# S5's four outputs moved from retention's tiles 4 to 7 into tiles 2 to 5

### What does this kernel compute?

```python
def _ab_mixer(h, pos, ...):
    z = (h @ w_in).astype(F32)
    u, q, k, v, g = jnp.split(z, cuts, axis=-1)
    y_s5, s_re, s_im = _s5(u, ...)
    q = _rotary(q...); k = _rotary(k...) * (RET_DK ** -0.5)
    o, ret_new = _retention(q, k, v, ret0)
    o = o * lax.rsqrt(jnp.mean(o * o, axis=-1, keepdims=True) + NORM_EPS)
    y_ret = jax.nn.silu(g) * o.reshape(bsz, l, RET_WIDTH)
    y = jnp.concatenate([y_s5, y_ret], axis=-1).astype(h.dtype) @ w_out

def _s5(u, ...):
    bu = einsum('blgh,gph->blgp', ug, bb)      # complex: re and im
    s = lax.associative_scan(...)              # diagonal complex recurrence over time
    y = Re(C s) + d_skip * ug
    y = jax.nn.gelu(y.reshape(bsz, l, S5_WIDTH))
    out = y * jax.nn.sigmoid(y @ glu_w + glu_b)

def _retention(q, k, v, s0):                   # per chunk of 128 tokens
    scores = einsum('bihd,bjhd->bhij', qc, kc) * decay
    o = einsum('bhij,bjhe->bihe', scores, vc) + einsum('bihd,bhde->bihe', qc * q_dec, s)
    s = chunk_dec * s + einsum('bjhd,bjhe->bhde', kc * k_dec, vc)
```

### Which lines change?

Outputs go into tiles 2 to 5, so that tiles 2 and 3 have an input and an output, and tiles 6 and 7 have neither. On each engine the output now stands earlier in its tile: on TensorE before the tile's output matmuls, on ScalarE ahead of the tile's squares, on VectorE at the head of the tile. `s5_free_pe` makes every user of banks 6 and 7 wait for the user before it, and two waits protect `bt`.

```diff
--- before.py
+++ after.py
@@ -1052,6 +1052,22 @@
 
 
 
+
+S5_V, S5_Y = {0: 0, 1: 1, 2: 2, 3: 3}, {2: 0, 3: 1, 4: 2, 5: 3}
+
+
+def s5_free_pe(K, seg, t, kind):
+
+    order = [(tt, k) for tt in range(8) for k, at in (("y", S5_Y), ("v", S5_V)) if tt in at]
+    n = order.index((t, kind))
+    if n > 0:
+        tt, k = order[n - 1]
+        if k == "v":
+            K.pe.wait_ge(K.S["s_rot"], seg, S5_V[tt])
+        else:
+            K.pe.wait_ge(K.S["s_skip"], seg, S5_Y[tt], 1)
+
+
 def s5_v_pe(K, seg, ft):
 
     S, L = K.S, K.L
@@ -1062,9 +1078,8 @@
     if ft == 0 and seg == 0:
         K.pe.wait_ge(S["s_it"], 1, 1)
         K.pe.wait_ge(S["s_it"], "k", 3, 1)
-    if ft > 0:
-        K.pe.wait_ge(S["s_rot"], seg, ft - 1)
-    elif seg > 0:
+    s5_free_pe(K, seg, ft, "v")
+    if ft == 0 and seg > 0:
         K.pe.wait_ge(S["m_ln"], seg, 0, len(spans(seg)) - 1)
     for pl in range(4):
         j = 4 * ft + pl
@@ -1095,6 +1110,8 @@
     tt(L.tq[0], bre, ce, M, 0)
     tt(L.tq[1], bim, se, M, 1)
     V.wait_ge(S["s_tt"], seg, ft, 1)
+    if ft in S5_Y:
+        V.wait_ge(S["s_gelu"], seg, S5_Y[ft], 1)
     tt(L.bt[0], L.tq[0], L.tq[1], A, 2)
     V.wait_ge(S["s_tt"], seg, ft, 2)
     tt(L.tq[0], bim, ce, M, 3)
@@ -1147,9 +1164,7 @@
     if ft == 0:
         K.pe.wait_ge(K.D["t_in"], seg, 7 if seg == 0 else "sE")
         K.pe.wait_ge(S["s_keep"], "col0", seg, 1)
-        K.pe.wait_ge(S["s_rot"], seg, 3)
-    else:
-        K.pe.wait_ge(S["s_skip"], seg, ft - 1, 1)
+    s5_free_pe(K, seg, ft + 2, "y")
     K.pe.wait_ge(S["s_sb"], seg, ft, 1)
     for g2 in range(2):
         rows = slice(64 * g2, 64 * g2 + 64)
@@ -1168,6 +1183,7 @@
     v, V, S, L = K.nc.vector, K.dve, K.S, K.L
     for g2 in range(2):
         V.wait_ge(S["s_yps"], seg, ft, g2)
+        V.wait_ge(S["s_scan"], seg, min(ft + 1, 3), 1)
         if ft > 0:
             V.wait_ge(S["s_gelu"], seg, ft - 1, g2)
         for pl in range(4):
@@ -1426,6 +1442,8 @@
     for t in range(8):
         if t + 1 < len(steps):
             ret_vg_pe(K, seg, *steps[t + 1])
+        if t in S5_Y:
+            s5_y_pe(K, seg, S5_Y[t])
         K.pe.wait_ge(S["r_scm"], seg, t)
         K.pe.wait_ge(S["r_tok"], seg, t, 0)
         if t > 0:
@@ -1450,10 +1468,8 @@
             ret_ytr_pe(K, seg, t - 1, 128)
         if t + 1 < len(steps):
             ret_sc_pe(K, seg, *steps[t + 1])
-        if t < 4:
-            s5_v_pe(K, seg, t)
-        else:
-            s5_y_pe(K, seg, t - 4)
+        if t in S5_V:
+            s5_v_pe(K, seg, S5_V[t])
     ret_ytr_pe(K, seg, 7, 128)
 
 
@@ -1502,14 +1518,14 @@
     for t in range(8):
         if t + 1 < len(steps):
             ret_tok_act(K, seg, *steps[t + 1])
+        if t in S5_Y:
+            s5_gelu_act(K, seg, S5_Y[t])
         ret_ss_act(K, seg, t, 128, K.ps[3])
         K.act.wait_ge(S["r_state"], seg, t)
         K.act.wait_ge(S["r_o"], seg, t)
         K.nc.scalar.copy(out=K.Sretb, in_=K.Sret).then_inc(S["r_st16"](seg, t), 1)
         if t > 0:
             ret_y_act(K, seg, t - 1, 128)
-        if t >= 4:
-            s5_gelu_act(K, seg, t - 4)
     ret_y_act(K, seg, 7, 128)
 
 
@@ -1547,6 +1563,8 @@
     ret_scm_dve(K, seg, 0, 128)
     steps = ret_steps(seg)
     for t in range(8):
+        if t in S5_Y:
+            s5_skip_dve(K, seg, S5_Y[t])
         V.wait_ge(S["r_kv"], seg, t)
         if t > 0:
             V.wait_ge(S["r_st16"], seg, t - 1)
@@ -1556,13 +1574,11 @@
         ins.then_inc(S["r_state"](seg, t), 1)
         if t + 1 < len(steps):
             ret_scm_dve(K, seg, *steps[t + 1])
-        if t < 4:
-            s5_in_dve(K, seg, t)
+        if t in S5_V:
+            s5_in_dve(K, seg, S5_V[t])
         ret_ytok_dve(K, seg, t, 128, K.ps[3])
-        if t < 4:
-            s5_scan_dve(K, seg, t)
-        else:
-            s5_skip_dve(K, seg, t - 4)
+        if t in S5_V:
+            s5_scan_dve(K, seg, S5_V[t])
         if t == 5:
             s5_last_dve(K, seg)
```

### Where does the old version spend its time?

One profiled execution on the slowest core, in us unless ns is written; L12 is line 12 of the kernel. 1 busy time (PEld: TensorE's weight loads), 2 busy tenths in 40 slices (PEclk: granted clock), 3 DMA queues, 4 the chain that ended last, 5 costly groups with the idle time before them and its releaser, 6 DMA issues.

```text
span 2348.6 us, 33226 instructions; the slowest of 8 cores (2333.1 to 2348.6 us)
## 1 busy us (share of the span) xinstructions
PE 1943.4 (83%) x10953; PEld 1074.0 (46%) x10953; DVE 1196.9 (51%) x2424; ACT 994.1 (42%) x1879; POOL 328.5 (14%) x442
## 2 busy tenths in 40 slices
PE   2576879999998688789999586499999878699996
PEld 0243555666554346556666133234444433334442
DVE  6867446664252435446651478266633434456622
ACT  2245515664154431136651354445532554445521
POOL 4845000000010110010000005000000111110000
PEclk9877659999998775579999698599999987599998
DMA  6042365441622214425414940444425312044323
GB/s 151 19 74 93 86 145 94 73 70 32 94 46 36 36 41 131 116 58 100 73 37 79 276 81 1 86 78 76 70 38 85 69 28 36 10 85 75 64 48 99
DMA packets 118070, 175.62 MB, mean 75 GB/s; under 512 B 14720, under 2 KB 86528, under 8 KB 117120
## 3 DMA queue, kind: packets, MB, share of 16 engines
q0 software_dynamic: 27360, 105.92, 27.1%
q1 hardware_dynamic: 82096, 63.38, 9.5%
q10 hardware_dynamic: 8448, 4.20, 0.6%
HBM read 246.02 MB, written 32.76 MB: 119 GB/s over the span
## 4 chain that ended last, share of the span: by engine, by line
PE 62%; DVE 15%; ACT 8%; issue 6%; DMA 4%; POOL 3%; SPq 1%; DVEq 0%; ACTq 0%; POOLq 0%
PE ps L373 26%; PE ps L427 12%; PE ps L2015 4%; PE ps L277 4%; PE ps L2417 2%; DVE arena L253 2%; PE ps L884 2%; DMA xT<-xp 2%; PE ps L2006 2%; DVE Shg L2328 1%; PE ps L1384 1%; PE ps L2235 1%; PE ps L2234 1%; DVE arena L2073 1%; DVE arena L226 1%
## 5 line engine op out<-in xcount | busy, mean ns | idle before, releaser
L373 PE MATMUL ps<-arena 128*128 128x384 bf16 (+2 forms) x3520 | 632.3, 342 | 2.9 <-DVE arena L253 2.8
L373 PEld LDWEIGHTS ps<-arena 128*128 128x128 bf16 x3520 | 344.6, 98 | 290.0 <-issue 9.5
L427 PE MATMUL ps<-arena 128*128 128x384 bf16 (+2 forms) x1760 | 317.9, 343 | 4.2 <-DMA arena<-wd 4.2
L427 PEld LDWEIGHTS ps<-arena 128*128 128x128 bf16 x1760 | 172.6, 98 | 148.0 <-issue 7.0
L245 ACT ACTIVATE arena<-xT 128x384 bf16<-128x384 f32 (+2 forms) x160 | 87.8, 554 | 337.5 <-DVE xT L449 247.3
L2015 PE MATMUL ps<-arena 128*128 128x384 bf16 (+2 forms) x960 | 200.5, 370 | 32.0 <-DVE arena L2086 17.3
L514 DVE SCALAR_TENSOR_TENSOR arena<-arena,consts_sb 128x512 f32<-128x512 f32 (+2 forms) x176 | 131.9, 750 | 180.8 <-ACT arena L485 180.8
L492 ACT ACTIVATE arena<-arena 128x512 f32<-128x512 f32 (+2 forms) x176 | 112.9, 644 | 133.3 <-DVE arena L517 101.0
L449 DVE TENSOR_TENSOR xT<-xT,ps 128x384 f32<-128x384 f32 (+2 forms) x80 | 47.0, 593 | 230.4 <-PE ps L427 230.2
L475 ACT COPY arena<-ps 128x384 f32<-128x384 f32 (+2 forms) x220 | 110.3, 501 | 123.3 <-PE ps L373 121.8
L485 ACT ACTIVATE arena<-ps,consts_sb 128x384 f32<-128x384 f32 (+2 forms) x220 | 157.5, 716 | 0.0
(11 more groups left out here) (251 smaller groups left out, 2454.3 us busy)
## 6 DMA issues: line engine op xcount, KB each, us to landing
arena<-wgu POOLq DMA_DIRECT2D x88, 512.0 KB, 6.1
arena<-wd POOLq DMA_DIRECT2D x32, 704.0 KB, 7.8
arena<-wc POOLq DMA_DIRECT2D x32, 512.0 KB, 7.0
arena<-wab POOLq DMA_DIRECT2D x20, 512.0 KB, 12.2
arena<-wo POOLq DMA_DIRECT2D x16, 512.0 KB, 6.2
arena<-hg SPq DMA_DIRECT2D x32, 256.0 KB, 3.1
hg_s<-arena SPq DMA_DIRECT2D x32, 256.0 KB, 2.5
arena<-ret SPq DMA_DIRECT2D x16, 256.0 KB, 4.5
```

Of the source, the lines that this page charges most:

```text
L373: ins = nc.tensor.matmul(K.ps[3 * u + ci][:, 0:n], lhsT=w[:, u, k, :], rhs=L.hT[:, k, c0:c0 + n], start=k == 0, stop=k == KT - 1)
L427: ins = K.nc.tensor.matmul(K.ps[b][:, 0:n], lhsT=w[:, f, :], rhs=L.actT[:, f, c0:c0 + n], start=f == 0, stop=f == FT - 1)
```

### What were the times without the change?

| what | value |
|---|---|
| median time of 3 runs | 2349.29 us |
| profiled execution: time, span of its slowest core | 2350.12 us, 2348.6 us |
| PE, DVE, ACT, POOL busy | 83%, 51%, 42%, 14% of the span |
| chain that ended last, by engine | PE 62%, DVE 15%, ACT 8%, issue 6%, DMA 4%, POOL 3% |
| retention's tiles and the wait behind them, second segment | from about 1403 to 1523.7 us |
| matmuls of one output (24, L1159 and L1161) on PE | about 3.0 us |
| one feature tile's work on POOL (L1134 to L1141) | about 8.5 us |
| the GLU's weights, issue to landing | 7.3 us |

### What was predicted before the run?

TensorE's wait for S5's outputs behind the second segment's tiles was the limit, then the GLU's weights. Second segment -15, first segment +3 net, sum -12 us: 2337 us, 2329 to 2348 in 8 of 10 cases.

### What happened to the run time?

The edit hardly moved the run time (-0.29%).

The kernel takes 2343.97 us with the change (median of 15 runs) and 2350.5 us without it (median of 15 runs beside them). The ratio is 0.9971, with a 95% interval of 0.9962 to 0.9979: 6.8 us less (4.9 to 8.9).

The account below looks back on a forecast made before the run.

Parts of the forecast that it names:

- The wait and what would end it next: Behind the second segment's tiles: the GLU's weights limit next, there at about 1508.5, 15 us sooner than 1523.70.
- Why the wait was so long: Behind the second segment's last gelu: S5's outputs shuffle through DRAM some 20 us from the gelu, beside tiles 6 and 7.
- The price in the tiles: Retention's tiles with S5 woven in: they end some 6 us later in the first segment, 2 to 3 in the second.
- 2 us each for tiles 2 and 3: Tiles with an input: VectorE is busy 12.16 of 12.90 us, so an output's 2.15 us lengthens each by 2 us.
- nothing for tile 4: Tile 4: the output's matmuls and gelu with table load stand ahead of ScalarE's squares, for 0 us more.
- 2.5 for tile 5: Tile 5: the output's matmuls and gelu with table load stand ahead of ScalarE's squares, for 2.5 us more.
- the 3 to 4 us that tile 7 of the second segment gives back: Second segment's tile 7 gives back 3 to 4 us; the first segment's, still with value matmuls, gives back less.
- The step that failed for tiles 4 and 5: Tiles 4 and 5: 3 us of output matmuls and the gelu, previously hidden behind value matmuls, add 0 and 2.5 us.
- The first segment's sample part: Behind the first segment's tiles: last skip gone, shuffle clear of the sample states; 6 us later tiles become 3 us net loss.
- The way to the other side: Gelu ahead of squares stretches tiles 2 to 5 by 4 us or more, some 30; wait loses 10; 2365 us; slower 0.08.

### Why was the prediction right, and where its sum was off?

Forecast was 2337 us, 12 us less, with 2329 to 2348 as the range; measured was 0.9971 of the time before, 6.8 us less. The direction and the mechanism held; the gain was about half of that forecast.

**What made the kernel faster.** In the second segment 25.0 us lay between the end of retention's last tile and the GLU's matmuls, nearly all of it TensorE's wait for S5's outputs on their way through DRAM. With the outputs two tiles sooner the round trip ran beside tiles 6 and 7, and that stretch fell to 6.4 us (means of eight cores). That is 18.6 us, and it is the main cause of the measured gain. With the change in the second segment alone that whole segment's gain stayed (94.3 us from the end of tile 0 to the GLU, against 108.8) and the kernel took 2338.3 us.

**The wait and what would end it next: right.** The forecast took 15 us for the second segment, its longer tiles included, because the GLU's weights, issued behind the last tile, would be the next limit. They are: 6.91 us to land, then the GLU. Measured were 14.5 us.

**Why the wait was so long: an incomplete reason.** The forecast took some 20 us for the round trip wherever it stood. Of these, about 8 were not the trip's own: it ran against 2.5 MB of weights issued just before, and in the changed kernel it took some 11 us. Its eight writes took 11.1 us to land there and 2.1 us without. With the outputs left in tiles 4 to 7 and only 2 MB of weights held back, the wait was 17.0 us instead of 25.0 and the kernel took 2341.81 us, 0.9964 of before. So of the 18.6 us some 8 are also to be had by clearing the DMA engines, and some 10.6 needed the earlier outputs. The sum was not hurt, since the weights were the limit afterwards either way.

**The price in the tiles: the term that was too small.** The forecast gave 6 us for the first segment's tiles and 2 to 3 for the second's; measured were 8.6 and 4.2. By tile: 2 us each for tiles 2 and 3 were 0.4 and 2.5 in the first segment, 0.7 and 1.5 in the second; nothing for tile 4 was 1.3 and 1.5; 2.5 for tile 5 were 4.5 and 3.9; the 3 to 4 us that tile 7 of the second segment gives back were 3.4.

The step that failed for tiles 4 and 5 is the one that counted only the gelu, and only in tile 5. An output at the head of the tile lays its 3 us of matmuls, half of its skip and its gelu one after the other between the value matmuls and the squares. With the gelu alone moved behind the squares, tile 4 took 12.5 us and tile 5 13.3 and 12.9: the gelu's place cost 1.2 to 1.4 us in tile 4, where nothing was forecast, and 2.1 to 2.3 in tile 5, close to the 2.5 forecast. The other 2 us of tile 5 are the output's matmuls and skip, which the forecast put at nothing. With the outputs of tiles 4 and 5 wholly at the end of their tile, as before the change, those tiles took 12.4 and 11.1 us, exactly as before, and the kernel took 2331.77 us, 12 us less than with the change.

For tiles 2 and 3 the forecast read VectorE's busy time in a tile of the second segment (12.16 of 12.90 us) as the limit and added the skip's 2.15 us to it. VectorE was not what the tile waited for. The chain of waits of the kernel before (core 5), through tile 2 of the second segment:

```profile
1430.58 0.72 DVE arena L1120 x2
...
1431.73 1.22 POOL arena L1138
...
1440.13 0.21 POOL arena L1575
...
1440.59 0.35 DVE arena L1538
```

It runs from the scan (L1120) through GpSimd's back-rotation to a small GpSimd operation (L1575) and only then to VectorE's outputs (L1538). The skip stands behind the scan and so runs beside GpSimd. In tile 2 it took up idle time of VectorE in the first segment, and other VectorE operations became shorter (last section). In tile 3 VectorE waited for something that the forecast had at nothing there, the output's matmuls: 2.8 us in the first segment and 1.7 in the second (means of eight cores). The two tiles cost 2.9 and 2.2 us instead of 4, by another way than forecast; that they come as near as that is luck.

**The first segment's sample part: a term that did not exist.** The forecast let some 3 us of the first segment's loss be won back, because the shuffle would be out of the way of the sample states' transfers and the last skip would no longer stand behind the tiles. The stretch between the last tile and the GLU went from 67.4 to 66.9 us, no more. The chain of waits there, of the kernel before (core 5), from the sample tokens' S5 matmuls to the first of their retention's and to the last state's update:

```profile
274.67 1.88 PE ps L1245 x64
...
288.38 1.80 PE ps L1628 x8
...
332.28 0.89 DVE arena L1674 x4
```

and of the changed kernel (core 2):

```profile
280.88 1.81 PE ps L1261 x64
...
294.55 1.80 PE ps L1644 x8
...
339.35 0.89 DVE arena L1690 x4
```

From first to last 57.6 us before and 58.5 after: the stretch moved as a block. Between these rows its chain goes through TensorE's matmuls and through the sample states' own stores (4.5 to 6.8 us each), and the shuffle is not on it. Together the two terms make the difference: 14.5 less 8.1 is 6.4, where 15 less 3 was forecast; of the 5.1 us too much in the first segment, some 2.6 are its tiles and some 2.5 this part.

**The way to the other side** supposed that each of tiles 2 to 5 would be stretched by 4 us or more in both segments. Only tile 5 came to that (4.5 and 3.9 us). Its own terms, 30 us less 10, would have made it 2369 us and not 2365.

### What carries over to other kernels?

When a block of work moves to an earlier tile, choose its place inside that tile by what each engine's next step on the loop is: here the same outputs cost 10.9 us more at the head of two tiles than at their end. When an engine waits for a round trip through DRAM, look at what else was issued in the same microseconds before moving the work that feeds it; holding back 2 MB that nobody needed yet won as much as the whole reordering. And a stage that runs once with and once without a following wait is better treated case by case: the change paid 14.5 us where the wait was, and cost 8.1 us where there was none.

### What did the runs show of the hardware?

**Small transfers beside large ones.** The packets of the kernel before (core 5) from 1507 to 1518 us, while the last write of the shuffle was on its way; queue kind, packets, MB, share of the DMA engines:

```profile
q0 software_dynamic: 480, 1.70, 78.5%
q1 hardware_dynamic: 1152, 0.52, 19.4%
```

**The clock came onto the path.** As long as the value matmuls lay beside other waits, their speed mattered little: before the change those of tile 4 took 5.0 to 6.0 us on the eight cores, and tiles 2 and 3 took 12.9 to 13.1 on all of them. In the changed kernel the chain of the second segment runs through those of tiles 4 to 7. Busy time by stretch on core 2, for the value matmuls of tile 4 in the first and in the second segment (stretch and its length in us; busy time of PE, PEld, DVE, ACT, POOL; granted clock; DMA share, GB/s):

```profile
208.40:214.50 6.10, 6.08 (x17) 2.19 (x16) 4.44 (x13) 0.58 (x1) 2.05 (x5) 0.55 0.01 3
...
1447.20:1451.70 4.50, 4.50 (x16) 1.76 (x15) 4.08 (x14) 0.58 (x1) 0.82 (x2) 0.75 0.00 0
```

The granted clock was 0.55 in one and 0.75 in the other, between its levels of 1.2 and 2.4 GHz (0.50 and 1.00 in these rows), and the same matmuls took 6.1 and 4.5 us. Before each, TensorE had been idle 5.58 us behind ScalarE's copy. What that costs can be read over the cores. In the first segment tile 3 took 15.7 or 15.8 us on the five cores where these matmuls took 6.1 to 6.6 us, and 15.1 on the three where they took 4.9 to 5.3. In the second it took 15.4 and 15.8 us on two cores (5.6 and 6.6 us of matmuls) and 14.1 to 14.3 on the other six (4.5 to 5.1). So the slower matmuls are worth 0.6 us of tile 3 on five cores, and 1.2 to 1.6 on two; on the other cores tile 3 grew without them.

**VectorE beside GpSimd.** One and the same VectorE operation on two SBUF operands took 0.69 or 1.58 us within one tile. From the timelines of the changed kernel (core 2), of VectorE and of the GpSimd operations beside it:

```profile
205.41 0.69 DVE L1101 TENSOR_TENSOR arena<-arena 128x512 f32<-128x512 f32 x1 [0.17 <-DVE arena L1101]
206.21 0.69 DVE L1101 TENSOR_TENSOR arena<-ps,arena 128x512 f32<-128x512 f32 x1
...
207.60 1.58 DVE L1101 TENSOR_TENSOR arena<-arena 128x512 f32<-128x512 f32 x1
```

```profile
205.47 1.76 POOL L1156 TENSOR_TENSOR arena<-arena 128x512 f32<-128x512 f32 x1
207.37 1.26 POOL L1158 TENSOR_TENSOR arena<-arena 128x512 bf16<-128x512 f32 x1
```

VectorE's operation at 205.41 came first and took 0.69 us, and the GpSimd operation that started just behind it took 1.76 instead of the usual 1.26. At 207.37 GpSimd came first with 1.26 us, and VectorE's took 1.58. The one at 206.21, with one operand in PSUM, took 0.69 us beside GpSimd. The Trainium skill, in "SBUF — State Buffer", section "SBUF: two separate sides", says that the two engines share a port pair, which one holds for a whole instruction while the other is blocked; these rows agree.

So a VectorE time read from one place in a tile need not hold in another, and that is part of why tile 2, whose VectorE list grew by 2.15 us, became only 0.4 to 0.7 us longer. Its operations on two SBUF operands took 2.98 us together before and 2.28 after in the first segment, 4.18 and 2.25 in the second. VectorE's idle time went from 1.85 to 0.81 us in the first and from 0.74 to 1.26 in the second (all means of eight cores). In the first segment 2.15 less 0.70 less 1.04 is 0.4; in the second 2.15 less 1.93 and 0.52 more is 0.7.
